# A router fed from the transposed residual, and a first expert whose weights wait in idle buffers

### Which function is being tuned?

```python
h = h + g1 * merge(pl, a_l, b_l)          # the residual
xl2 = rmsnorm(h, norm2_g) * (1.0 + sc2) + sh2   # rows that the router and the experts read

def hier_moe(xf, w_rg, b_rg, w_re, b_re, w_gate, w_up, w_down):
    glog = (xf @ w_rg) + b_rg              # 4 groups
    gsel = argmax(glog)
    elog_all = (xf @ w_re) + b_re          # 32 experts, 8 in a group
    top_p, top_i = top_k(softmax(elog_all[gsel]), 2)
    ...
    hb = silu(xb @ w_gate[e]) * (xb @ w_up[e])    # 1024 -> 512, the rows of expert e
    y = (hb @ w_down[e]) * weight                 # 512 -> 1024
```

### What does the change do?

The table of experts' weights gets a third set. Expert 0 now uses xT, the modulation rows' area and two other areas that are idle in the routing; experts 1, 3, 5, ... use EXPERT_SLOTS[0] and experts 2, 4, ... EXPERT_SLOTS[1]. SyncE loads expert 0, 1 and 2 before the expert stage, and expert e from 3 on when expert e - 2 is through. The two loads of g2b rows move from the routing to the end of the queue of gathers on GpSimd, since their area now holds half of expert 0's down weights.

The router reads the transposed residual itself: the scale (1 + sc2) * norm2_g goes into a copy of the router's matrix for each stream (wrm), the shift into a bias made by 16 extra small matmuls in the first layer and 8 in the second (rbm), and the inverse norm is applied to the 36 logits. The transposes and part of the router's matmuls are placed between the output projection's tiles. The experts still need the modulated rows: ScalarE now scales them, and GpSimd multiplies and adds the modulation before it stores them. A few lines of bookkeeping are left out.

```diff
@@ -170,8 +170,9 @@
             where[L][name] = (slot, uses[slot] - 1, tenant[L][slot])
             tenant[L][slot] = name
         expert_use.append(list(uses))
-        for s in range(6):
-            uses[s] += PAIRS
+        for par in range(2):
+            for s in EXPERT_SLOTS[par]:
+                uses[s] += PAIRS - par
 
     with ExitStack() as ctx:
@@ -241,6 +242,10 @@
         wr = area(8, 8 + KD * 36 / KB).rearrange("p (k n) -> p k n", k=KD)
         rb = area(9.25, 9.25 + 36 / KB)
 
+        wrm = area(9.4375, 11.6875).rearrange("p (s k n) -> p s k n", s=2, k=KD)
+        rbm = area(11.6875, 11.6875 + 72 / KB).rearrange("p (s n) -> p s n", s=2)
+        mod2c = area(100, 100 + 40 / KB).rearrange("p (j k) -> p j k", j=5)
+        sqj = area(12, 16)
         aT = area(24, 32).rearrange("p (k t) -> p k t", k=4)
         bT = area(0, 8).rearrange("p (k t) -> p k t", k=4)
@@ -255,6 +260,9 @@
         junk = area(96, 100)
 
         ring45 = area(48, 80).rearrange("p (s n) -> p s n", s=2)
+        first_gate = xT[:].rearrange("p k t -> p (k t)").rearrange("p (k n) -> p k n", k=KD)
+        first_up = area(80, 96).rearrange("p (k n) -> p k n", k=KD)
+        first_down = [area(16, 24), area(96, 104)]
         xg = area(0, 8).rearrange("p (b n) -> p b n", b=2)
         yb = area(8, 12).rearrange("p (b n) -> p b n", b=2)
         g2b = area(16, 24).rearrange("p (s n) -> p s n", s=2)
@@ -526,7 +538,7 @@
                         sp.wait_ge(*attended.at(L, len(attention_steps(L))))
                         for par in range(2):
                             s = EXPERT_SLOTS[par][2]
-                            sp.dma_start(slot3(s, 2), experts[2][:, par]).then_inc(loaded[s], 16)
+                            sp.dma_start(slot3(s, 2), experts[2][:, 1 + par]).then_inc(loaded[s], 16)
@@ -550,27 +562,36 @@
                     dst = slot_ap(slot)[:, 0:k * n].rearrange("p (k n) -> p k n", k=k)
                     sp.dma_start(dst, src).then_inc(loaded[slot], 16)
 
-                def fetch_pair(i, first):
+                def fetch(e, par, first):
+                    for j in range(3):
+                        s = EXPERT_SLOTS[par][j]
+                        if first:
+                            if s >= MIX_SLOTS:
+                                continue
+
+                            sp.wait_ge(*release(L, tenant[L][s]))
+                            src = experts[j][:, e]
+                        else:
+                            src = experts[j][:, bass.ds(e, 1)].rearrange("p o k n -> p (o k) n")
+
+                            sp.wait_ge(*main[L].at(done[j], e - 1))
+                            alone(sp)
+                        sp.dma_start(slot3(s, KD if j < 2 else 2), src).then_inc(loaded[s], 16)
+
+                fetch(1, 0, True)
+                fetch(2, 1, True)
+
+                sp.wait_ge(*residual_added.at(L, 2 * len(tiles_of(L))))
+                for f in range(2):
+                    sp.dma_start(first_down[f], experts[2][:, 0, f]).then_inc(first_down_in.sem, 16)
+                sp.wait_ge(*logits_done.at(L, 1))
+                sp.dma_start(first_gate, experts[0][:, 0]).then_inc(first_gate_up_in.sem, 16)
+                sp.wait_ge(*nrm[2 * L + 1].at("ready", len(tiles_of(L))))
+                sp.dma_start(first_up, experts[1][:, 0]).then_inc(first_gate_up_in.sem, 16)
+                with sp.Fori(1, PAIRS - 1) as i:
                     for par in range(2):
-                        for j in range(3):
-                            s = EXPERT_SLOTS[par][j]
-                            e = 2 * i + par
-                            if first:
-                                if s >= MIX_SLOTS:
-                                    continue
-
-                                sp.wait_ge(*release(L, tenant[L][s]))
-                                src = experts[j][:, e]
-                            else:
-                                src = experts[j][:, bass.ds(e, 1)].rearrange("p o k n -> p (o k) n")
-
-                                sp.wait_ge(*main[L].at(done[j], e - 1))
-                                alone(sp)
-                            sp.dma_start(slot3(s, KD if j < 2 else 2), src).then_inc(loaded[s], 16)
-
-                fetch_pair(0, True)
-                with sp.Fori(1, PAIRS) as i:
-                    fetch_pair(i, False)
+                        fetch(2 * i + 1 + par, par, False)
+                fetch(NE - 1, 0, False)
 
                 sp.wait_ge(*routed.at(L, 1))
                 n_over = sp.value_load(numi[0:1, OVER:OVER + 1], min_val=0, max_val=OVER)
@@ -862,27 +883,52 @@
                         ins.then_inc(branch_done.sem, 1)
 
 
+                s2 = nrm[2 * L + 1]
+
+                def turn_residual(i):
+                    pe.wait_ge(*residual_added.at(L, nt + i + 1))
+                    if i:
+                        pe.wait_ge(*s2.at("copied", i))
+                    for k in range(KD):
+                        ins = pe.transpose(ps[:, 5 + k // 4, (k % 4) * P:(k % 4 + 1) * P], h[:, tiles[i], tk(k)], ident)
+                    ins.then_inc(s2.sem("turned"), 1)
+
+                def logits(i):
+                    pe.wait_ge(*s2.at("copied", i + 1))
+                    for k in range(KD):
+                        ins = mm(ps[:, 4, i * 36:(i + 1) * 36], xT[:, k, tk(tiles[i])], wrm[:, stream(tiles[i]), k, :],
+                                 k == 0, k == KD - 1)
+                    if i == nt - 1:
+                        ins.then_inc(logits_done.sem, 1)
+
                 pe.wait_ge(*merged.at(L, 2 * KD))
                 n = 0
                 for half in range(2):
                     w = slot3(take(f"out{half}"), KD)
-                    for t in tiles:
+                    for i, t in enumerate(tiles):
                         if n >= 4:
                             pe.wait_ge(*residual_added.at(L, n - 3))
                         for k in range(KD):
                             ins = mm(ps[:, n % 4, :], mT[:, k, tk(t)], w[:, k, :], k == 0, k == KD - 1)
                         ins.then_inc(residual_done.sem, 1)
                         n += 1
-
-
-                pe.wait_ge(*residual_added.at(L, n))
-                turn_norm(L, 1, tiles)
-                pe.wait_ge(*nrm[2 * L + 1].at("copied", nt))
-                pe.wait_ge(*router_in.at(L, 64))
-                for i, t in enumerate(tiles):
-                    for k in range(KD):
-                        ins = mm(ps[:, 4, i * 36:(i + 1) * 36], xT[:, k, tk(t)], wr[:, k, :], k == 0, k == KD - 1)
-                ins.then_inc(logits_done.sem, 1)
+                        if half:
+                            if i:
+                                turn_residual(i - 1)
+                            if i >= 2:
+                                logits(i - 2)
+                    if half == 0:
+
+                        pe.wait_ge(*router_scaled.at(L, 1))
+                        for st in range(stream(tiles[0]), 2):
+                            for k in range(KD):
+                                ins = mm(ps[:, 7, st * 36:(st + 1) * 36],
+                                         mod2c[:, 2 + st, k:k + 1].broadcast_to([P, P]), wr[:, k, :], k == 0, k == KD - 1)
+                        ins.then_inc(router_shift_done.sem, 1)
+                if nt > 1:
+                    logits(nt - 2)
+                turn_residual(nt - 1)
+                logits(nt - 1)
 
                 pe.wait_ge(*choices_ready.at(L, 1))
@@ -909,66 +955,79 @@
                         ins = pe.transpose(ps[:, 0, k * CAP:k * CAP + rows], byk[:, k, :], ident[0:rows, 0:rows])
                     ins.then_inc(X.sem("xg_turned"), 1)
 
-                def gate_up(X, b, i, par, weights_in):
+                def gate_up(X, b, i, par, slots, weights_in):
 
                     pe.wait_ge(*X.at("xgT_ready", b + 1))
-                    g_, u_, _ = EXPERT_SLOTS[par]
-                    weights_in(g_, i)
-                    weights_in(u_, i)
-
-                    w = ring4[:, g_:g_ + 2, :].rearrange("p s (k n) -> p s k n", k=KD)
+                    if slots is None:
+                        pe.wait_ge(*first_gate_up_in.at(L, 32))
+                        for k in range(KD):
+                            for m, w in enumerate((first_gate, first_up)):
+                                for hf in range(2):
+                                    own = slice(DE // 2 * hf, DE // 2 * (hf + 1))
+                                    ins = mm(ps[CAP * hf:CAP * hf + rows, 1 + 4 * m, 0:DE // 2], xgT[:, par, k, 0:rows],
+                                             w[:, k, own], k == 0, k == KD - 1)
+                        ins.then_inc(X.sem("up_done"), 1)
...
                     for k in range(KD):
                         for hf in range(2):
                             ins = mm(ps[CAP * hf:CAP * hf + rows, 1 + par, :].rearrange("p (s n) -> p s n", s=2),
```

(133 more changed lines are left out.)

10 lines of the change are left out of this document (6 added, 4 removed).

### Where does the old version spend its time?

One profiled execution on the slowest core, in us unless ns is written; L12 is line 12 of the kernel. 1 busy time (PEld: TensorE's weight loads), 2 busy tenths in 40 slices (PEclk: granted clock), 3 DMA queues, 4 the chain that ended last, 5 costly groups with the idle time before them and its releaser, 6 DMA issues.

```text
span 2126.4 us, 22372 instructions
## 1 busy us (share of the span) xinstructions
PE 1767.1 (83%) x8799; PEld 861.5 (41%) x8799; DVE 508.7 (24%) x973; ACT 381.4 (18%) x622; POOL 118.3 (6%) x199
## 2 busy tenths in 40 slices
PE   5998897999985887787888399979968888888884
PEld 3445666544443332233332145658732222222221
DVE  2223755201234010000100323861141000000002
ACT  3321336300010000000000245362010000000001
POOL 0000000000000000000000100000001000000000
PEclk8999998999985999999999799999978999999897
DMA  9756473312230999999999811324446999999993
GB/s 356 219 196 226 176 253 105 119 63 69 119 138 23 406 410 410 404 414 414 410 411 420 301 49 60 119 60 159 146 193 240 420 421 419 417 415 417 415 417 150
DMA packets 115166, 562.36 MB, mean 264 GB/s; under 512 B 14168, under 2 KB 16392, under 8 KB 82336
## 3 DMA queue, kind: packets, MB, share of 16 engines
q1 hardware_dynamic: 93088, 516.86, 61.4%
q0 software_dynamic: 11424, 30.96, 4.8%
q10 hardware_dynamic: 10592, 13.65, 1.8%
HBM read 546.68 MB, written 21.04 MB: 267 GB/s over the span
## 4 chain that ended last, share of the span: by engine, by line
PE 55%; DMA 31%; DVE 7%; ACT 3%; issue 2%; SPq 1%; POOLq 0%; DVEq 0%; ACTq 0%; POOL 0%
PE ps L597 52%; DMA ring<-in_w_up 29%; DMA ring<-in_w_ada 1%; PE ps L803 1%; SPq L569 1%; DMA scr<-expert_outputs,scr 0%; PE ps L606 0%; DVE scr L1734 0%; SPq L551 0%; DVE scr L1319 0%; DVE scr L1735 0%; DVE scr L1321 0%; PE ps L909 0%; ACT scr L1172 0%; DVE scr L1426 0%
## 5 line engine op out<-in xcount | busy, mean ns | idle before, releaser
L597 PE MATMUL ps<-ring,scr 128*32 128x512 f32 (+2 forms) x2240 | 590.9, 648 | 121.8 <-DMA ring<-in_w_up 117.7
L597 PE MATMUL ps<-scr 128*128 128x128 f32 (+5 forms) x2072 | 369.9, 466 | 92.0 <-DVE scr L1710 38.2
L597 PEld LDWEIGHTS ps<-ring,scr 128*32 128x32 f32 (+2 forms) x2240 | 188.5, 140 | 519.6 <-issue 483.1
L597 PE MATMUL ps<-xT,ring 128*128 128x512 f32 (+1 forms) x896 | 328.1, 523 | 8.0 <-ACT scr L1061 4.6
L597 PEld LDWEIGHTS ps<-scr 128*64 128x64 f32 (+3 forms) x2072 | 169.2, 154 | 239.6 <-issue 183.3
L1706 DVE TENSOR_TENSOR scr<-scr,ps 128x256 f32<-128x256 f32 x64 | 26.9, 421 | 875.9 <-ACT scr L1224 875.9
L597 PEld LDWEIGHTS ps<-xT,ring 128*128 128x128 f32 x896 | 172.4, 193 | 156.1 <-issue 142.4
L597 PE MATMUL ps<-ring,xT 128*128 128x512 f32 (+1 forms) x448 | 171.7, 540 | 6.6 <-issue 6.6
L1224 ACT ACTIVATE scr<-ps 128x256 f32<-128x256 f32 x64 | 24.5, 383 | 632.0 <-PE ps L597 632.0
L597 PEld LDWEIGHTS ps<-ring,xT 128*128 128x128 f32 x448 | 84.5, 192 | 84.4 <-issue 81.5
L1228 ACT COPY scr<-ps 128x512 f32<-128x512 f32 x64 | 37.5, 585 | 355.8 <-PE ps L597 355.8
(11 more groups left out here) (236 smaller groups left out, 1072.4 us busy)
## 6 DMA issues: line engine op xcount, KB each, us to landing
scr<-in_w_down SPq DMA_DIRECT2D x64, 2048.0 KB, 22.9
ring<-in_w_gate SPq DMA_DIRECT2D x64, 2048.0 KB, 17.5
ring<-in_w_up SPq DMA_DIRECT2D x64, 2048.0 KB, 22.8
ring<-in_w_ada SPq DMA_DIRECT2D x24, 2048.0 KB, 11.3
ring<-in_w_in SPq DMA_DIRECT2D x20, 2048.0 KB, 8.5
scr<-mod_rows POOLq DMA_DIRECT2D x16, 512.0 KB, 5.7
ring<-in_w_out SPq DMA_DIRECT2D x4, 2048.0 KB, 11.1
expert_outputs<-scr ACTq DMA_DIRECT2D x64, 128.0 KB, 8.0
```

The source lines that it names most:

```text
L597: return pe.matmul(o, a, b, start=first, stop=last)
```

### How fast was the old version?

| what | value |
|---|---|
| median time of 3 runs | 2131.63 us |
| the profiled execution's own time | 2128.53 us |
| its span in the profile | 2126.4 us |
| TensorE busy, share of the span | 1767.1 us, 83% |
| VectorE / ScalarE / GpSimd busy | 508.7 / 381.4 / 118.3 us |
| mean DMA rate over the span | 264 GB/s |
| first layer: last output projection read by VectorE / first expert's first matmul | 616.36 / 678.24 us |
| second layer: the same | 1561.89 / 1605.51 us |
| second layer: router matmuls | 1573.55 us, 7.04 us long, 32 instructions |
| first layer: routing table done (copy of the first expert's indices) | 672.25 us |
| last two experts of the first layer: gate and up begin | 1161.55 and 1176.97 us |
| four loads of a 512 KB modulation row spread over 128 partitions (L1808) | issued from 630.5 us on, two in each layer |

### What was predicted before the run?

Both expert stages were taken as bound by weight loads at 410 GB/s. The load and router terms gave 2128 us, VectorE's waits for GpSimd 2142 (chance 0.55); the forecast was 2139 us, between 2123 and 2150.

### What happened to the run time?

The edit hardly moved the run time (+0.34%).

The changed kernel takes 2136.12 us (median of 9 runs, 2131.55 to 2139.65) against 2128.84 us for the kernel before (9 runs, 2126.40 to 2133.18). The ratio is 1.0034 with a 95% interval of 1.0025 to 1.0042: slower by 7 us.

The account below looks back on a forecast made before the run.

Parts of the forecast that it names:

- the forecast's two courses: Whole kernel: 2128 us without further effects, or 2142, at most 2147, if VectorE waits for GpSimd; the latter given 0.55.
- the wait for GpSimd: Routing choices: each small VectorE operation waits for a GpSimd one, ending choices 11 us later in layer one, 4 in two.
- the router's gain: From output projection's end to logits: 27.5 us against 28.3 in the first layer, 16 against 18.7 in the second.
- the experts' stages: Weight-load-bound stages: net 4 us gained in layer one, 3 in two; 2.5 and 0.5 us back in each.
- terms of the third set of weights: Expert stages: 15.3 us of loads moved to idle time, restart 12.5 us later; net gain 4 us, then 3.
- The two g2b loads: Expert stages: 1 MB of loads now falls into the saturated stretch, costing 2.5 us in each layer.
- expert 0's finer matmuls: Expert stages: expert 0's matmuls, made finer by the change, cost 0.5 us in each layer.

### Why was the prediction right, and where its terms were off?

The forecast was 2139 us, slower with a chance of 0.53, between 2123 and 2150 us. The kernel takes 2136.1 us against 2128.8. The direction and the main cause were right, but it is luck that the size fits so well: the forecast lay 7.4 us over the 2131.6 us from which it started, and 7.3 us were measured. The 2139 us lie between the forecast's two courses, 2128 without the wait for GpSimd (its own terms add up to 2127) and 2142 with it, and several terms cancelled. The wait was put at 15 us and the stretches grew by 21.5; the router's gain was put at 3.5 us and was 17.3; the experts' stages were to be 1 us shorter and were 3.1; and 9 us came in stretches where the forecast had nothing: 4.1 behind the first layer's last expert, 3.0 in the second layer up to its output projection, 1.9 between the choices and expert 0.

**The main cause of the slowdown is that VectorE's small routing operations wait for GpSimd's modulation of the rows.** From the logits to the choices takes 21.1 us in the first layer instead of 6.0, and 11.2 instead of 4.9 in the second. With GpSimd's two operations for each tile taken out, and nothing else changed, it takes 6.4 and 5.1 us and the kernel 2113.2 us, 14.7 us faster than the kernel before (12.3 by the ratio of 0.9942). The router half alone, with no weights loaded into idle buffers, still takes 2133.2 us, 3.8 to 5.4 us more than before, with the same 20.74 us of busy VectorE in 24 us, while the DMA engines move 138 GB/s instead of 311. So it is the two engines and not the loads.

The forecast had put this wait at 11 and 4 us; the stretches grew by 15.2 and 6.3, of which 0.4 and 0.2 are the logits' reading, now in one operation for each tile. The step that was mis-sized is the duration of one GpSimd operation, taken as 2 us from bounds of 1.2 and 2.7; it is 2.35 us, and the issue of a store, 0.59 us, stands behind every second one. So the last of the eight ended 19.3 us behind the logits and not 14. Seven of the eight operations of the first layer still ran or were to run when the logits came. Six of VectorE's seven long operations there last 2.2 to 2.9 us, about a whole GpSimd one: VectorE's chain is let go when a GpSimd operation ends, and the next operation that has to wait comes when GpSimd has just begun its next one or is about to.

The Trainium skill says in SBUF — State Buffer, "Who interferes with whom", that a VectorE instruction with two SBUF inputs contends with a GpSimd instruction that reads SBUF. Of the two-port modes it says that whoever issues first has the shared ports for the whole instruction and that the other is fully blocked. The trace shows such full blocking for two SBUF inputs: 2.82 us for an operation of 0.17, ended with GpSimd's (639.94 and 639.90 us). It doesn't show the order: this one began 0.43 us ahead of the GpSimd operation's record, while GpSimd was issuing a store, and waited all the same. The issue by itself is not what held it: a VectorE operation of the same kind, with 64 columns, that ran wholly within the 0.59 us of the second layer's last store issue, with no GpSimd operation behind it, took its usual 0.23 us. Whether the GpSimd operation begins before its record stays open. The Trainium skill also says there that `tensor_scalar` can contend through its two-port mode. Here a TENSOR_SCALAR of 16 columns took 2.20 us beside a GpSimd operation, and one of 32 columns took 1.86 us beside a memset that only writes. For an add of 2048 columns the Trainium skill gives 4497 ns on GpSimd and 2293 on VectorE (GPSIMD Engine Reference, "3.1 Elementwise — side-by-side cycle accounting"), a ratio of 1.96; for 1024 columns the traces show 2.35 us on GpSimd and 1.23 on VectorE, a ratio of 1.91, which agrees.

**The router's gain was mis-sized.** The forecast counted 0.8 us gained in the first layer and 2.7 in the second from the output projection to the logits, since TensorE takes on extra transposes and matmuls. It was 10.8 and 6.5 us. The count used durations from the routing of the kernel before, where TensorE's granted clock (the share of its full speed) was 0.50 to 0.59 (close to the 1.2 GHz level): 12.0 us for 64 router instructions, 1.9 us for a tile's transposes. Between the tiles of the projection and just behind its last one the granted clock is 1.00 (the 2.4 GHz level): 3.66 us for 32 instructions, 1.04 us for a tile's transposes. Only the last tile's router instructions still ran at 0.50, with 3.63 us for 16. Before and after, in windows over these instructions (columns: length, busy us of TensorE, its weight loads, VectorE, ScalarE and GpSimd, granted clock, DMA share, GB/s):

```profile
632.70:644.70 12.00, 11.99 (x64) 11.86 (x64) 0.00 (x0) 1.25 (x1) 1.80 (x1) 0.59 0.36 117
```

```profile
623.70:628.00 4.30, 4.30 (x41) 4.28 (x40) 1.73 (x4) 2.27 (x4) 0.00 (x0) 1.00 0.76 240
...
630.80:634.40 3.60, 3.60 (x16) 3.46 (x16) 0.00 (x0) 3.60 (x4) 2.48 (x2) 0.50 0.99 423
```

In the first layer the shift's 32 instructions took 3.7 us where the forecast had 6, the transposes 4.7 instead of 7.7, and the router's 64 instructions 9.2 instead of 12.0. That is 8.2 of the 10.0 us by which the forecast was short there.

Against the 17.3 us gained stand 15.2 and 6.3 us up to the choices and 1.9 us from there to expert 0 in the first layer, where GpSimd's memset now meets a TENSOR_SCALAR (1.86 instead of 0.17 us): 23.4 us, so 6.1 us are lost in the profile. With the router half alone the memset met no such operation, and the same stretches lost 4.2 us.

**The terms of the third set of weights held.** A whole expert's load moved out of the saturated stage is 15.3 us at 410 GB/s, yet the forecast saw 3 to 4 us a layer, because the loads restart when expert 1 is through and not expert 0. The restart is 22.4 us behind the first matmul instead of 9.5. With the third set alone and the g2b loads (the rows of the second gate) left out, the two experts' stages took 503.1 and 485.9 us instead of 507.7 and 489.6. The two g2b loads were put at 2.5 us a layer; they cost 5.4 to 6.0 us in both layers together. The third set alone takes 2130.3 us, 2.4 more than before and within the noise (ratio 1.0005, 0.9995 to 1.0016), and 2124.9 us, 4.1 less than before (0.9977, 0.9967 to 0.9988), when the g2b loads are left out as well. The 0.5 us a layer for expert 0's finer matmuls was not measured by itself.

**One effect was not foreseen.** The weight buffers change roles, so the second layer's first two projection weights (4 MB) can be loaded only when the first layer's last expert is through with its gate and up weights, and no longer when the one before it is. They were issued at 1171.5 us before and at 1190.3 after, just ahead of the last expert's outputs. The last store then takes 6.2 instead of 2.3 us, and the second layer starts 4.1 us later behind the last expert (47.0 instead of 43.0 us). It is the third set that does this: with it alone this stretch took 46.7 us, with the router half alone 43.4. With these loads held back until the store was done, the store was fast but the gathers took 11.3 instead of 5.2 us, and the kernel 2137.3 us, no better. That points to the overlap of 4 MB with the last expert's matmuls as the thing that was lost; a place for them that costs nothing was not tried.

### What carries over to other kernels?

Work moved from VectorE to GpSimd isn't off the path when VectorE runs a chain of small dependent operations beside it: each may wait for a whole GpSimd operation, so ask first what else runs in that window. Price small matmuls at the clock of the place where they will stand, not of the place from which they come. An expert loaded ahead into spare buffers shortens a load-bound stage only by its load less the compute that now stands ahead of the restart, and every load pushed into that stage for the sake of its buffer is paid in full: here 2.7 to 3.0 us for 1 MB in each layer.

### What did the runs show of the hardware?

- Whether a VectorE operation has to wait for a GpSimd one depends on its kind. Beside a 128x1024 GpSimd operation, a VectorE operation on two SBUF tensors (0.17 us alone) took up to 2.82 us and a TENSOR_SCALAR 2.20 us. A TENSOR_REDUCE stayed at 0.17 us and four operations with one input in PSUM at 0.74 us together. GpSimd's own twelve operations all took 2.34 to 2.38 us. The waiting time is shown as busy time of VectorE, so only the duration of the single operation gives it away.
- 16 router instructions (128x36, float32) took 1.87 us at a granted clock of 1.00 and 3.63 us at 0.50, so these small matmuls follow the clock almost fully.
- A store of 128 KB issued 6.6 us behind the second of two 2 MB loads of another engine's queue took 6.2 us. It took 2.3 where these loads had been issued 19 us ahead of it or more, and 2.25 where they were held back behind it.
- Without GpSimd's modulation the kernel would be 0.6% faster than before; a complete kernel that does this work in another place was not tried.
